# Layer 0's K and Q from the input without its shift, the shift added as a bias of the output channel

## What was changed

The first pass now writes `u0`, the normed input times the scale, without the shift. K and Q are formed from `u0`. Their sums are copied raw (float32) to SBUF, and a second pass adds a bias for each output channel, the product of the shift columns and the same K and Q weights. The scale blocks of `w_ada` are loaded first, the shift blocks behind Q's; their columns are formed after every second Q tile. The input with its shift, which V, the gates and the rest read, is formed by a second set of 16 norms and 16 scale-and-shift passes during Q. K's and Q's slots are released by `p_bias`.

```diff
             for flat, col in ((p0t_flat, (dr * NT + tp * 2) * 512), (vw_flat, (dr * NT + tp * 2) * 520)):
                 FREED.append((j * 2 + dr, flat[:, col:col + 1024]))
 
+        u0 = p0t_flat.rearrange("p (c t) -> p c t", c=KC)
+        k_raw = vw_flat[:, 0:8192].bitcast(F32).rearrange("p (i t) -> p i t", i=8)
+        q_raw = arena[:, 0:8192].bitcast(F32).rearrange("p (i t) -> p i t", i=8)
+
         def acc(i):
 
             return FREED[i][1].bitcast(F32)
...
 
             return w * 16 + (HEAD.index((h, c)) if l == 0 and w == 0 else h * 8 + c)
 
+        def raw(st, i):
+            return (a_raw if i % 2 else d_raw).pre((4 if st == "q" else 0) + i // 2)
+
         def x_loaded(h, c):
             return x_ld[h * 4 + c // 2].pre(0)
 
...
         for h in range(2):
             assign(("ms", 0, 0, h))
 
-        ADA0 = [(w + k // 2, k % 2) for k in range(4) for w in (0, 2)]
-        for k, (ng, p) in enumerate(ADA0):
-            if k == 2:
+        ADA0 = [(w + k // 2, k % 2) for w in (2, 0) for k in range(4)]
+        for k, (ng, p) in enumerate(ADA0[0:4]):
+            if k == 1:
                 for i in range(6):
                     assign_unit(0, "kf", i)
             assign(("ada0", ng, p), ("ada", 0, ng, p), bank=k % 2)
...
 
         for l in range(depth):
             if l == 0:
-                for st, tiles in (("kf", (6, 7)), ("q", range(8))):
-                    for i in tiles:
-                        assign_unit(0, st, i)
-                        for piece in MOD_Q.get(f"{st}{i}", ()):
-                            load_mod(0, piece)
+                for i in (6, 7):
+                    assign_unit(0, "kf", i)
+                for i in range(8):
+                    assign_unit(0, "q", i)
+                    if i % 2:
+                        ng, p = ADA0[4 + i // 2]
+                        assign(("ada0", ng, p), ("ada", 0, ng, p))
+                assign(("bias", 0), ("k", 0, 0), ("k", 0, 1), ("q", 0, 0), ("q", 0, 1))
                 assign(("g", 0))
+                for i in range(0, 8, 2):
+                    for piece in MOD_Q[f"q{i}"]:
+                        load_mod(0, piece)
                 for i in range(4):
                     assign_unit(0, "v", i)
                     for piece in MOD_Q.get(f"v{i}", ()):
...
             if name in COL:
                 c = COL[name]
                 kc, tile = (4, 7) if c in BY_ROWS else (KC, 5 + 2 * p)
-                return w_in[l, IN_BLOCKS.index(c) * 2 + p], kc, DONE[name].at(l, tile)
+                return w_in[l, IN_BLOCKS.index(c) * 2 + p], kc, p_bias.pre(0) if l == 0 and name in ("k", "q") else DONE[name].at(l, tile)
             if name == "ada":
                 return w_ada[rest[0] * 2 + p], KC, p_ada0.pre(ADA0.index((rest[0], p)))
             if name == "adaT":
...
                         m = mm(ps[:, n:n + 1], wv[:, kc, n * 128:(n + 1) * 128], scond[:, kc:kc + 1], kc == 0, kc == KC - 1)
                 m.then_inc(p_ada0.sem, 1)
 
-            def k_head(tiles, chunks):
-
+            def unshifted(st, wkey, done, tiles, chunks):
                 for kc in chunks:
                     for i in tiles:
                         n, h = i % 4, i // 4
-                        wv, ld = weight("k", 0, n // 2)
+                        wv, ld = weight(wkey, 0, n // 2)
                         q.wait_ge(ld)
-                        q.wait_ge(a_u.at(0, u_place(0, 0, h, kc)))
-                        ps = tile(("kf", 0, i), ev(0, "kf", i)) if kc == 0 else bank("kf", 0, i)
-                        m = mm(ps, wv[:, kc, n % 2 * 128:n % 2 * 128 + 128], u_fm[:, kc, half(h)], kc == 0, kc == KC - 1)
+                        q.wait_ge(a_u0.pre(HEAD.index((h, kc))))
+                        ps = tile((st, 0, i), raw(st, i)) if kc == 0 else bank(st, 0, i)
+                        m = mm(ps, wv[:, kc, n % 2 * 128:n % 2 * 128 + 128], u0[:, kc, half(h)], kc == 0, kc == KC - 1)
                         if kc == KC - 1:
-                            m.then_inc(p_kf.sem, 1)
+                            m.then_inc(done.sem, 1)
 
             def gates(l):
                 ps = tile(("g", l), d_gp.at(l, 0))
...
             mean_square(0, 0, 0)
             mean_square(0, 0, 1)
             q.wait_ge(a_sc.pre(0))
-            for k in range(0, KC, 2):
+            for k in range(4):
                 ada0(k)
-                ada0(k + 1)
-                k_head(range(6), (k, k + 1))
+                unshifted("kf", "k", p_kf, range(6), (2 * k, 2 * k + 1))
             for i in range(2):
                 q.wait_ge(d_cdiag.pre(i))
                 mm(tile(("crep", i), d_crep.pre(i)), ones_mean_bf[:], tmp_b[i][:]).then_inc(p_crep.sem, 1)
             q.wait_ge(d_init.pre(0))
             for l in range(depth):
                 if l == 0:
-                    proj_fm(0, "kf", ("k", 0), p_kf, (6, 7))
-                    proj_fm(0, "q", ("q", 0), p_q, range(8))
+                    unshifted("kf", "k", p_kf, (6,), range(KC))
+                    unshifted("kf", "k", p_kf, (7,), range(KC))
+                    for i in range(8):
+                        unshifted("q", "q", p_q, (i,), range(KC))
+                        if i % 2:
+                            ada0(4 + i // 2)
+                    ps = tile(("bias", 0), d_bias.pre(1))
+                    q.wait_ge(d_sh.pre(0))
+                    for i in range(8):
+                        wv, ld = weight("kq"[i // 4], 0, i % 4 // 2)
+                        for kc in range(KC):
+                            m = mm(ps[:, i:i + 1], wv[:, kc, i % 2 * 128:i % 2 * 128 + 128], shift0[:, kc:kc + 1], kc == 0, kc == KC - 1)
+                    m.then_inc(p_bias.sem, 1)
                     gates(0)
                     proj_tm(0, "v", ("v", 0), p_v, None, range(4))
                 else:
...
                 place = u_place(l, w, h, c)
                 q.wait_ge(d_xn.at(l, place))
                 if w == 0:
-                    q.wait_ge(d_AB.pre(c // 2) if l == 0 else d_AB.at(l - 1, 1))
+                    q.wait_ge(d_mod0.pre(4 + c // 2) if l == 0 else d_AB.at(l - 1, 1))
                 else:
                     q.wait_ge(d_AB.at(l, 0))
                     q.wait_ge(p_gate.at(l, 47))
...
                 for c in range(KC):
                     square(0, 0, h, c)
                 rstd(0, 0, h)
-            for h, c in HEAD:
-                to_u(0, 0, h, c)
+            for k, (h, c) in enumerate(HEAD):
+                q.wait_ge(d_xn0.pre(k))
+                q.wait_ge(d_AB.pre(c // 2))
+                copy(u0[:, c, half(h)], xn_t[k % 2], AB[:, 0, 0, c:c + 1]).then_inc(a_u0.sem, 1)
 
             for l in range(depth):
                 if l == 0:
-                    copies(0, "kf", p_kf, fm(kf_fm), (1, 3, 5, 7), lambda i: KSC)
-                    copies(0, "q", p_q, fm(q_fm), (1, 3, 5, 7))
+                    for i in range(1, 8, 2):
+                        q.wait_ge(p_kf.pre(i))
+                        copy(k_raw[:, i, :], bank("kf", 0, i)).then_inc(a_raw.sem, 1)
+                    for k in range(4):
+                        q.wait_ge(p_q.pre(2 * k + 1))
+                        copy(q_raw[:, 2 * k + 1, :], bank("q", 0, 2 * k + 1)).then_inc(a_raw.sem, 1)
+                        for h, c in HEAD[4 * k:4 * k + 4]:
+                            to_u(0, 0, h, c)
+                    q.wait_ge(d_bias.pre(1))
+                    for i in range(1, 8, 2):
+                        q.wait_ge(a_raw.pre(i // 2))
+                        act(fm(kf_fm)(i), k_raw[:, i, :], AF.Identity, scale=KSC, bias=bias0[:, i % 4:i % 4 + 1]).then_inc(a_ev.sem, 1)
+                    for i in range(1, 8, 2):
+                        q.wait_ge(a_raw.pre(4 + i // 2))
+                        act(fm(q_fm)(i), q_raw[:, i, :], AF.Identity, bias=bias0[:, 4 + i % 4:5 + i % 4]).then_inc(a_ev.sem, 1)
+                    n_ev[0] += 8
                 else:
                     copies(l, "kf", p_kf, fm(kf_fm), (1, 3), lambda i: KSC)
                     rstd(l, 0, 1)
...
                 else:
                     q.wait_ge(x_loaded(h, c))
                 k = u_place(l, w, h, c)
-                if l or k > 1:
-                    q.wait_ge(a_u.at(l, k - 2) if k > 1 else a_u.at(l - 1, k + 30))
+                q.wait_ge(a_u.at(l, k - 2) if k > 1 else a_u.at(l - 1, k + 30) if l else a_u0.pre(14 + k))
                 tt(xn_t[k % 2], x_fm[:, c, half(h)], rs_t[h], ALU.mult).then_inc(d_xn.sem, 1)
 
             def squares_summed(l, w, h, *ks):
...
                    scond[:, i * 4:i * 4 + 4].unsqueeze(2).to_broadcast([128, 4, 128]), ALU.mult).then_inc(d_cdiag.sem, 1)
             squares_summed(0, 0, 1, 0, 1, 2, 3, 4)
 
-            def scales0(k):
-                for n in (2 * k, 2 * k + 1):
-                    ng, p = ADA0[n]
-                    piece = ng * 4 + p * 2
-                    q.wait_ge(p_ada0.pre(n))
```

(66 more changed lines are left out.)

## The computation

```python
def trunk_layer(x, cond, ...):
    mod = (silu(cond) @ w_ada + b_ada)[:, None, :]
    sh1, sc1, gt1, sh2, sc2, gt2 = split(mod, 6, axis=-1)
    u = rmsnorm(x, g_norm1) * (1 + sc1) + sh1
    proj = u @ w_in
    xp, su, sv, q, k, v, o_pre, gate_pre, br_pre = split(proj, points, axis=-1)
    # q, k (k scaled by 128 ** -0.5), v, gate_pre: bidirectional mLSTM scan
    # xp: pooling; su, sv: gated chunks; o_pre, br_pre: gates
    ...
    x = x + gt1 * (merged @ w_out)
    u2 = rmsnorm(x, g_norm2) * (1 + sc2) + sh2
    x = x + gt2 * (square(relu(u2 @ w_ff1)) @ w_ff2)
```

## Where the time went without the edit

| what | value |
|---|---|
| time, median of 3 runs | 2125.48 us (2122.13 to 2413.34) |
| profiled execution: its time, its span | 2118.53 us, 2116.8 us |
| spans of the eight cores | 2105.6 to 2116.8 us |
| TensorE busy | 2021.1 us (95%) |
| VectorE, ScalarE busy | 1206.5 us (57%), 732.4 us (35%) |
| TensorE busy in 20 to 60 us, core 4 | 20.65 us of 40 |
| TensorE busy in 60 to 120 us, core 4 | 59.40 us of 60 |
| mean busy share of the DMA engines, 30 to 70 us | 1.04 to 1.05 |
| one norm of 128x512 on VectorE, one scale-and-shift on ScalarE | 688 ns, 805 ns |
| granted TensorE clock, 30:40, 40:50, 50:60, 60:70, 70:80 us | 1.00, 0.66, 0.77, 0.89, 1.00 |

### Its profile

The page is one execution under the profiler, slowest core; times in us unless marked ns, Lnnn a source line. Parts: engine busy times, 40 slices in busy tenths (PEclk is TensorE's granted clock), DMA queues, the critical chain, the costliest instruction groups (busy, mean ns, idle before and its releaser), DMA issues.

```text
span 2116.8 us, 31997 instructions; the slowest of 8 cores (2105.6 to 2116.8 us)
## 1 busy us (share of the span) xinstructions
PE 2021.1 (95%) x10319; PEld 959.5 (45%) x10517; DVE 1206.5 (57%) x2416; ACT 732.4 (35%) x1467; POOL 220.0 (10%) x420
## 2 busy tenths in 40 slices
PE   3999999999999999999999999999999999999998
PEld 1444444444445444444444544444444544444444
DVE  2687787652458775654336867565343877652112
ACT  4244325220344422631043552443023444263201
POOL 1110011111001000111100100011200100000100
PEclk9999999999999999999999999999999999999999
DMA  9997794999446483599924756469964475434522
GB/s 187 179 158 139 95 159 76 169 170 172 80 85 161 89 124 77 93 177 154 150 47 124 160 91 102 88 109 171 158 116 73 125 152 87 77 70 87 92 48 80
DMA packets 110048, 251.31 MB, mean 119 GB/s; under 512 B 44224, under 2 KB 45248, under 8 KB 109888
## 3 DMA queue, kind: packets, MB, share of 16 engines
q0 software_dynamic: 59904, 213.02, 58.6%
q1 hardware_dynamic: 49984, 36.25, 7.8%
HBM read 422.31 MB, written 12.65 MB: 205 GB/s over the span
## 4 chain that ended last, share of the span: by engine, by line
PE 83%; DMA 5%; DVE 4%; issue 4%; SPq 3%; ACT 1%; DVEq 0%; POOL 0%; ACTq 0%; POOLq 0%
PE psum L655 83%; SPq L1697 2%; DVE s_C L1191 1%; DMA s_wslot<-w_ff 1%; DMA s_arena<-s_arena 1%; DMA s_wslot<-w_ada 1%; DMA s_wslot<-w_in 1%; DMA s_x_fm<-x 1%; ACT s_arena L962 1%; DVE s_ftiles L1191 0%; DVE s_C L1194 0%; ACT s_u_fm L962 0%; DVE s_arena L1194 0%; DVE s_p0t L1191 0%; ACT s_Cd_bf L962 0%
## 5 line engine op out<-in xcount | busy, mean ns | idle before, releaser
L655 PE MATMUL psum<-s_u_fm,s_wslot 128*128 128x512 bf16 x4258 | 983.8, 382 | 28.2 <-ACT s_u_fm L962 10.8
L655 PEld LDWEIGHTS psum<-s_u_fm,s_wslot 128*128 128x128 bf16 x4352 | 422.5, 98 | 526.3 <-issue 45.5
L655 PE MATMUL psum<-s_arena,s_wslot 128*128 128x512 bf16 x2003 | 476.3, 380 | 8.8 <-DMA s_arena<-s_arena 6.4
L655 PEld LDWEIGHTS psum<-s_arena,s_wslot 128*128 128x128 bf16 x2048 | 200.5, 98 | 249.9 <-issue 11.2
L962 ACT ACTIVATE s_ftiles<-psum 128x512 f32<-128x512 f32 x224 | 133.7, 597 | 371.4 <-PE psum L655 362.3
L1194 DVE SCALAR_TENSOR_TENSOR s_x_fm<-psum,s_modfm,s_x_fm 128x512 f32<-128x512 f32 x128 | 95.7, 750 | 291.5 <-PE psum L655 291.5
L962 ACT ACTIVATE s_tmpb<-psum 128x512 bf16<-128x512 f32 x256 | 151.6, 596 | 260.8 <-PE psum L655 255.3
L655 PE MATMUL psum<-s_wslot,s_u_fm 128*128 128x512 bf16 x996 | 230.5, 379 | 1.5
L1222 DVE SCALAR_TENSOR_TENSOR s_wslot<-s_wslot,s_crep 128x1024 bf16<-128x1024 bf16 x176 | 212.1, 1219 | 22.6 <-DMA s_wslot<-w_adaT 22.6
L962 ACT ACTIVATE s_ftiles<-s_x_fm 128x512 bf16<-128x512 f32 x108 | 63.8, 621 | 306.2 <-DVE s_x_fm L1194 301.5
L655 PEld LDWEIGHTS psum<-s_wslot,s_u_fm 128*128 128x128 bf16 x1024 | 98.1, 98 | 108.3
(11 more groups left out here) (141 smaller groups left out, 1597.3 us busy)
## 6 DMA issues: line engine op xcount, KB each, us to landing
s_wslot<-w_in POOLq DMA_DIRECT2D x104, 512.0 KB, 9.9
s_wslot<-w_ff POOLq DMA_DIRECT2D x104, 512.0 KB, 7.9
s_wslot<-w_adaT POOLq DMA_DIRECT2D x88, 512.0 KB, 13.1
s_wslot<-poolm POOLq DMA_DIRECT2D x36, 512.0 KB, 5.4
s_wslot<-w_branch POOLq DMA_DIRECT2D x24, 512.0 KB, 8.0
s_arena<-w_ff POOLq DMA_DIRECT2D x24, 512.0 KB, 17.9
c_out<-s_Cout SPq DMA_DIRECT2D x32, 258.0 KB, 7.7
s_wslot<-w_out POOLq DMA_DIRECT2D x16, 512.0 KB, 6.7
```

Source lines behind the costliest of these rows:

```text
L655: return t_.matmul(out, lhsT=lhsT, rhs=rhs, start=start, stop=stop)
```

## On the chip

New time over old: 1.0076, so slower.

| | before | changed |
|---|---|---|
| time, median | 2126.1 us | 2139.31 us (2137.06 to 2141.05) |
| ratio, 95% interval | | 1.0076 (1.0049 to 1.0102) |
| profiled execution, span of the slowest core | 2116.8 us (core 4) | 2135.1 us (core 5) |
| spans of the cores | 2105.6 to 2116.8 us | 2118.7 to 2135.1 us |
| scan's start on that core | 129.07 us | 145.31 us |

The ratio leaves out disturbed executions, such as the one of 2413.34 us of the kernel before. By the ratio the change costs 16 us (interval 10 to 22); the median of the changed kernel lies 13.8 us over that of the three undisturbed executions before. The last two lines of the table say where: the scan of layer 0 starts 16.2 us later, and what follows takes 2 us more.

A forecast was written before the change was run, and what follows sets the result against it. Loads were taken to bound the kernel to about 63 us, then TensorE and K's transposes to set the scan's start. TensorE alone would give -3 us, but later transposes, mostly won back, made it +2: 2127 us, range 2114 to 2139.

The forecast's parts named there:

- The kernel is bound by loads until 63 us, then TensorE runs without a gap, and K's transposes can set the scan's start: Before the scan: loads bind to about 63 us, TensorE has no gap from 63.28, K's eviction helps set the start at 129.07.
- K's first six tiles done at 47 us, Q's blocks among the first eight: Kernel's head: four 0.5 MB blocks leave from before K's end, so six K tiles finish at 47 instead of 62.8 us.
- The second set of norms and affine passes about keeps step with Q: During Q: 16 more norms (688 ns) and 16 more affine passes (805 ns) on VectorE and ScalarE about keep pace.
- V's second block is issued about 8 us too late and costs 5 us of stall: Behind the bias products: K's and Q's four slots come free only there, delaying V's block about 8 us; 5 us stall.
- the sum: Up to the scan: the forecast's total, +2 us counted, where TensorE alone would have given -3.
- The transposes start 8 us later, near 75, and most of that is won back by less traffic beside them: Before the scan: K's transposes wait for the bias; at an unchanged 61.6 us the scan would start at 137, mostly recovered.
- The way to the other side: At the scan: transposes run faster once the head's loads are over, scan starts at 124 with TensorE, time 2120 us.

## Review

### Why the prediction was wrong

The forecast was 2127 us (2114 to 2139), no change. Measured was a clear loss of 0.76%, 16 us.

The main cause: K and Q can't be finished until their bias is there, and the shift columns for the bias come, in VectorE's order, behind the second pass of norms, which ends behind Q. TensorE stands 4.18 us for them, the bias products end at 80.2 us, not near 72, and then V's second weight block, held back until then because K's and Q's weights kept four of the eight slots, the blocks behind it and K's eight transposes all want the DMA engines at once. The scan starts at 145.3 instead of 129.1 us, and the rest of the kernel takes 2 us more.

The runs that took parts away say how much each weighs. With the second pass left out, transposes in place, the ratio falls from 1.0076 to 1.0038, by 8 us. With layer 0's transposes replaced by plain copies the changed kernel gets 10 us faster, from 1.0076 to 1.0028 of the time before, and the kernel before gets 3 to 4 us faster by the same edit (0.9983): some 6 us of the loss are the collision with the transposes. The interval of this difference includes zero; the traces bear it out, as the waits for the gates and for K are gone with the copies. The other 10 us stand without the transposes (1.0028 against 0.9983), clear of noise. Of these the new order of the head alone, with no bias and no second pass, has 2 us (0.9992 with the copies), within noise, and the correction put off behind it (second pass, bias, held slots) the other 7 or 8. The removal of the second pass and that of the transposes overlap, and each ratio is uncertain by 3 to 6 us, so the split is rough.

Point by point:

- **The kernel is bound by loads until 63 us, then TensorE runs without a gap, and K's transposes can set the scan's start.** Right.
- **K's first six tiles done at 47 us, Q's blocks among the first eight.** This step failed in size. The tiles were done at 54.7, and only Q's first block was among the first eight; the second was the ninth, issued at 25.1 us. With the loads out of the way, each pair of channel chunks goes through TensorE, VectorE and ScalarE in turn: the last three rounds begin at 34.2, 41.1 and 47.9 us, 6.9 us apart. These 7.7 us are nearly all that the gates were later than forecast: the wait of the next step added 4.2 us, and Q's run with its columns and the bias products took 1.6 and 2.3 us less than forecast.
- **The second set of norms and affine passes about keeps step with Q.** This step failed. Four norms and four scale-and-shift passes with two buffers take 4.3 us against TensorE's 3.9 for two Q tiles and their columns, and the last four scale-and-shift passes come behind the last shift block's columns, so TensorE stands for 4.18 us in front of the bias products. VectorE had the last shift columns at 75.7 us, but the copy that TensorE reads stands behind two more norms and ran at 78.04. The gates started at 80.05 us, not at 72, and at 80.55 before: the whole gain of the head was spent.
- **V's second block is issued about 8 us too late and costs 5 us of stall.** Right in kind. It was issued at 80.7 us, 17 us later than before, and cost 2.7 us on core 5, the slowest, and 2.6 to 4.6 us on the others. What the sum lacked was what follows it. VectorE stood 7.17 us for a modulation block issued behind V's, and the gates that TensorE needed stood behind that (5.66 us). And behind 4.18 us of idle time and the 64 one-column bias products TensorE ran V's first products at the lower of its two clock levels, 1.2 GHz (granted clock 0.50 from 80 to 90 us and 0.67 from 80 to 100, where the kernel before had 1.00): V's first 32 products took 10.9 us instead of 6.9, the next 32 took 9.0 instead of 7.1. From the start of the gates TensorE needed 60.9 us to be ready for the scan instead of 46.0; of these 14.8 us the two waits are 8.4 and the slower products 6. So TensorE alone was 14.3 us late at the scan where the sum had it 3 us early.
- **The transposes start 8 us later, near 75, and most of that is won back by less traffic beside them.** This step failed too. They started at 81.3 us, 14.3 later, and took 63.6 us to the last landing against 61.6: nothing was won back. The argument was that the bytes are the same and the DMA engines busy throughout; they were not, with a busy share of 0.90 instead of 1.03 from 60 to 80 us on the slowest core, and 0.60 on another. But that slack isn't the price by itself: with K's and Q's slots released early the share rose to 0.90 to 1.02 and the time didn't fall (1.0102).
- **The way to the other side, the scan at 124 us and a time of 2120.** It did not come; the transposes moved with the bias.

Four edits that took single waits away brought nothing on the slowest core: slots released early 1.0102, K evicted at once without its bias 1.0114, both 1.0078, modulation products moved behind the gates 1.0068. The first two stand higher than the changed kernel, though the intervals overlap. On the slowest core of each a wait for a weight block stands in the trace, in this order of 13.58, 17.20, 7.22 and 4.61 us. Even the new order of the head by itself (scale blocks first, K from the input without its shift, shift blocks between Q's tiles, no bias and no second pass) took 1.0058, since K done early sets its transposes against the last shift block (23.8 us to land, TensorE waiting 12.3) and the blocks behind it. With plain copies in place of the transposes that head is level with before (0.9992), but not ahead: its last shift block and V's blocks are still waited for, and V's products behind those waits run at a granted clock of 0.51, the 1.2 GHz level, from 80 to 90 us on the slowest core.

What stays open: how much of the 10 us that stand without the transposes is the slots' and how much the low clock's was not taken apart. A version with early slots and plain copies wasn't tried, nor one that holds the transposes back until V's blocks are there, nor one that loads V's blocks ahead of the three modulation blocks that stand before them in the queue (issued at 63.2, 67.0 and 70.9 us, V's first at 74.7).

### What to carry to other kernels

The stretch behind the head is supplied by the same DMA engines, and finishing K 8 us early was worth nothing here, as the blocks of the next stages were not there earlier too: follow the load queue's waits, not only TensorE's idle time. A correction that is put off can cost in three places: in the buffers that it holds, in the transfers that can't start before it, and in the low clock behind the gap that it opens. Look for all three before counting the gain; here the buffers alone, given back early, won nothing. And when an early producer releases a heavy transfer, ask which needed block it will now run beside.

### What the runs showed of the hardware

- Here the transposing DMAs loaded the engines far more than copies of the same bytes. From 64 to 146 us SyncE's queue took 39.8% of the 16 engines' time for 3.51 MB with eight transposes of 128 KB in it, and 18.2% for 3.70 MB with plain copies; the difference is 0.216 x 82 = 17.7 us of all sixteen for 1 MB. In the changed kernel it was 42.9% against 11.6%. Each figure is of the slowest core of one execution. The Trainium skill, Advanced Engine Details and Errata, section X-Bar Transpose, says that transposes are as fast as regular DMAs on trn2. In this mix of transfers they are not, and the measurement decides.
- A block of 0.5 MB landed in 5.5 us where little else was in flight and in 18 to 23 us beside the changed kernel's transposes; the longest were 29.7 us with the slots released early and 31.6 with the new head alone, where three were issued together. Transposes are not the whole of it: in the kernel before blocks took 13 to 17 us among other loads from 49 to 66 us and 13 to 21 beside its transposes, and in the changed kernel the median of the `w_in` blocks from 64 to 146 us was 20.7 us with transposes and 16.4 with copies. The loads and the transposes come from different queues. The Trainium skill, DMA: Bandwidth & Descriptors, section Issuing engines are not separate DMA queues, says that DMAs of all engines run on the same 16 DMA engines and interleave; the traces agree.
- The eight cores run the same program, but the collision falls differently on each: with the slots released early the scan started at 130 us on core 0 and at 149 on core 5, and with the new head alone the spans lay between 2109.1 and 2140.6 us, where the kernel before had 2105.6 to 2116.8. The time is that of the worst.
